# A head's values and gates as one 2x2 block product in seven products instead of eight, with block sums on VectorE and GpSimd

**Trace summary.** How to read it: one execution, slowest core, us unless ns; L and a number is a source line. 1 busy time by engine, 2 the same in 40 slices (tenths; PEclk the granted TensorE clock), 3 DMA queues, 4 the chain that set the end, 5 groups by cost and what they waited for, 6 DMA issues and landing times.

```text
span 878.6 us, 11791 instructions
## 1 busy us (share of the span) xinstructions
PE 840.2 (96%) x4343; PEld 467.3 (53%) x4343; DVE 331.6 (38%) x599; ACT 177.5 (20%) x356; POOL 157.4 (18%) x267
## 2 busy tenths in 40 slices
PE   6999999999999899999999978999899999999996
PEld 5887444444444555455545456864545555545552
DVE  2556765945302422111122087676511112211114
ACT  2010112112102221122121142331222212112112
POOL 0024000000003531122210105201632221112111
PEclk9999999999999999999999989999899999999999
DMA  9989999997568699999999998939889999889994
GB/s 336 386 320 391 376 349 352 365 380 312 219 252 324 266 402 422 421 422 420 422 422 421 414 406 317 377 121 420 345 315 422 419 421 422 363 337 423 421 396 129
DMA packets 70015, 317.29 MB, mean 361 GB/s; under 512 B 10040, under 2 KB 10299, under 8 KB 44367
## 3 DMA queue, kind: packets, MB, share of 16 engines
q1 hardware_dynamic: 62138, 306.52, 86.8%
q0 software_dynamic: 4432, 6.30, 2.3%
q10 hardware_dynamic: 3396, 3.80, 1.4%
HBM read 311.31 MB, written 15.20 MB: 372 GB/s over the span
## 4 chain that ended last, share of the span: by engine, by line
PE 78%; DMA 13%; DVE 3%; SPq 2%; issue 1%; ACT 1%; ACTq 0%; POOL 0%; DVEq 0%; POOLq 0%
PE bank L739 13%; PE bank L919 11%; PE bank L937 11%; PE bank L905 10%; PE bank L780 6%; PE bank L880 6%; DMA part<-outs 3%; PE bank L683 3%; DMA part<-in_moe_w_up 3%; DMA outs<-arena,row_id 2%; DMA ring<-in_ret_w_in 2%; PE bank L1145 2%; DMA turned<-y 2%; PE bank L732 2%; PE bank L1099 1%
## 5 line engine op out<-in xcount | busy, mean ns | idle before, releaser
L1810 DVE TENSOR_TENSOR arena<-bank,arena 128x256 f32<-128x256 f32 x34 | 20.9, 616 | 248.5 <-PE bank L919 248.5
L1579 DVE SCALAR_TENSOR_TENSOR part<-ring,cpad,part 128x1024 f32<-128x1024 f32 x84 | 111.1, 1323 | 3.1 <-DVE part L1579 0.7
L739 PE MATMUL bank<-ring,xnT 128*128 128x512 f32 x256 | 111.2, 592 | 0.0
L905 PE MATMUL bank<-ring,arena 128*64 128x512 f32 x416 | 92.1, 595 | 0.0
L937 PE MATMUL bank<-ring,arena 128*64 128x512 f32 x352 | 80.1, 596 | 1.6 <-issue 1.6
L919 PE MATMUL bank<-ring,arena 128*64 128x256 f32 x704 | 80.3, 381 | 0.2 <-DMA ring<-in_moe_w_up 0.2
L739 PEld LDWEIGHTS bank<-ring,xnT 128*128 128x128 f32 x256 | 48.4, 190 | 59.4 <-issue 59.3
L880 PEld LDWEIGHTS bank<-arena,y 128*128 128x128 f32 x544 | 63.7, 195 | 14.3 <-issue 14.3
L880 PE MATMUL bank<-arena,y 128*128 128x128 f32 x544 | 66.3, 281 | 0.0
L919 PEld LDWEIGHTS bank<-ring,arena 128*64 128x64 f32 x704 | 50.2, 137 | 30.2 <-issue 8.7
L1333 ACT ACTIVATE arena<-bank,modc,scale 128x128 f32<-128x128 f32 x68 | 25.6, 457 | 181.6 <-PE bank L880 181.6
(11 more groups left out here) (345 smaller groups left out, 1071.4 us busy)
## 6 DMA issues: line engine op xcount, KB each, us to landing
ring<-in_w_mod SPq DMA_DIRECT2D x48, 1024.0 KB, 12.0
ring<-in_moe_w_gate SPq DMA_DIRECT2D x48, 1024.0 KB, 15.6
ring<-in_moe_w_down SPq DMA_DIRECT2D x44, 1024.0 KB, 13.7
ring<-in_moe_w_up SPq DMA_DIRECT2D x40, 1024.0 KB, 13.2
ring<-in_ret_w_in SPq DMA_DIRECT2D x24, 1024.0 KB, 7.4
arena<-in_moe_w_down SPq DMA_DIRECT2D x12, 1024.0 KB, 17.5
arena<-in_moe_w_up SPq DMA_DIRECT2D x12, 1024.0 KB, 16.6
arena<-in_moe_w_gate SPq DMA_DIRECT2D x9, 1024.0 KB, 10.6
```

Source lines behind the costliest of these rows:

```text
L739: ins = pe.matmul(pair[tt][:], xnT[:, k, tok(tt)], w[:, k, :], start=(k == 0), stop=(k == KT - 1))
L905: ins = pe.matmul(bank[0][e * 64:(e + 1) * 64, :], xgT[:, k, e * 64:(e + 1) * 64], w(e, k), start=(k == 0), stop=(k == KT - 1))
L1579: ins = dve.scalar_tensor_tensor(o, w[:, k, :], c, o, ALU.mult, ALU.add)
```

**Timings so far.**

| | us |
|---|---|
| median of 3 executions | 876.35 |
| lowest, highest | 876.29, 879.54 |
| profiled execution, its time | 880.3 |
| profiled execution, span of its core | 878.6 |
| PE busy in the span | 840.2 (96%) |
| DVE busy | 331.6 (38%) |
| ACT busy | 177.5 (20%) |
| POOL busy | 157.4 (18%) |
| mean granted TensorE clock | 0.987 |

**Reference program.**

```python
def retention_mixer(xn, pos, w_in, w_out):
    proj = xn @ w_in
    q = proj[..., :D_MODEL].reshape(B, S, RET_HEADS, RET_DK)
    k = proj[..., D_MODEL:2 * D_MODEL].reshape(B, S, RET_HEADS, RET_DK)
    v = proj[..., 2 * D_MODEL:2 * D_MODEL + RET_V].reshape(B, S, RET_HEADS, RET_DV)
    g = proj[..., 2 * D_MODEL + RET_V:]
    ...
    o = retention(q, k, v.astype(jnp.float32))
    mu = jnp.mean(o, axis=-1, keepdims=True)
    var = jnp.mean(jnp.square(o - mu), axis=-1, keepdims=True)
    o = (o - mu) * lax.rsqrt(var + EPS)
    y = (jax.nn.silu(g.astype(jnp.float32)) * o.reshape(B, S, RET_V)).astype(xn.dtype)
    return y @ w_out
```

**Modification.** A head's gates G and values V over the two halves of the width (blocks of 512 of the contraction, here indices 0 and 1) and the two token tiles form a 2x2 by 2x2 block product. Before, it is eight block products of four matmuls each; after, it is seven, in a scheme of Strassen's form with fifteen sums.

- Sums of the input blocks (`xsum`, 128x512 each) are formed once, by GpSimd, in the middle of the rotary sums. They live in the tile of gates `gate[:, 2:4]`.
- For each head VectorE forms `extra = V0 - G0` (128x2048), and GpSimd forms three more differences of weight blocks (128x2048 each), written over the weights in their ring slots, and one sum of results (128x512).
- ScalarE copies two of the products raw; VectorE adds the others to them (six sums of 128x512 for each head, one operand in PSUM). Silu is then applied in place, and the rearrangement that was in the silu's write is now in the gating's read.
- The mod items are spread anew: two behind win item 3, three for each head, and two among the items of the output projection. Slots of win items are released by products, and two expert loads wait for the last product.

```diff
+KEY_MODS = [4, 5]
+HEAD_MODS = [[6 + 3 * h, 7 + 3 * h, 8 + 3 * h] for h in range(RH)]
+OUT_MODS = [18, 19]
...
+STREAM += [("wout", 0), ("wout", 1)] + [("mod", m) for m in OUT_MODS] + [("wout", 2), ("wout", 3)]
...
+            x = [[xnT[:, 4 * f:4 * f + 4, tok(tt)] for f in range(2)] for tt in range(TT)]
+            for hd in range(RH):
...
+                arrived(AT[("win", 5 + 2 * hd)], halves=(0,))
...
+                product(a, x[0][0], w[0][0])
+
+                pe.wait_ge(operand_sums, 1)
+                pe.wait_ge(w_diff, hd + 1)
+                product(c, xsum[0], extra[:])
+                if hd:
+                    turn_head(hd - 1, 0)
+
+                pe.wait_ge(rope_done, 8)
...
+                ins.then_inc(ret_scores, 1)
+                if hd:
+                    turn_head(hd - 1, 1)
+
+                pe.wait_ge(operand_sums, X_SUMS + 4 * hd + 1)
+                pe.wait_ge(raw_act, X_COPIES + 2 * hd + 1)
+                product(a, xsum[1], w[0][0])
+
+                arrived(AT[("win", 4 + 2 * hd)], halves=(1,))
+                pe.wait_ge(raw_act, X_COPIES + 2 * hd + 2)
+                product(c, xsum[3], w[1][1])
+                mod_gather(ms[0])
+
+                pe.wait_ge(operand_sums, X_SUMS + 4 * hd + 2)
+                pe.wait_ge(head_added, ADDS * hd + 1)
+                product(a, xsum[2], w[0][1])
+                mod_gather(ms[1])
+
+                arrived(AT[("win", 5 + 2 * hd)], halves=(1,))
+                pe.wait_ge(inner_ready, 2 * hd + 2)
+                product(bank[6], x[0][1], w[1][0])
+                mod_gather(ms[2])
+
+                pe.wait_ge(head_added, ADDS * hd + 3)
...
+                v = vh[:, hd % 2]
+                pe.matmul(bank[2][:], inner[:, 0:P], v[:, 0, :], start=True, stop=True).then_inc(o_done, 1)
+                pe.matmul(bank[3][:], inner[:, P:SEQ], v[:, 0, :], start=True, stop=False)
+                pe.matmul(bank[3][:], inner[:, SEQ:SEQ + P], v[:, 1, :], start=False, stop=True).then_inc(o_done, 1)
+
+                pe.wait_ge(operand_sums, X_SUMS + 4 * hd + 4)
...
+                product(bank[7], x[1][1], w[0][0])
```

VectorE:

```diff
+            for r in range(4):
...
+                    ins.then_inc(rope_mult, 1)
+                if r == 2:
+                    mod_main(KEY_MODS[0])
+
+            def difference(hd):
...
+                dve.tensor_tensor(extra[:], w[0][1], w[0][0], ALU.subtract).then_inc(w_diff, 1)
...
+            difference(0)
+            mod_main(KEY_MODS[1])
...
+            for hd in range(RH):
...
+                if hd:
+                    gated(hd - 1)
+                mod_main(ms[0])
...
+                dve.wait_ge(ret_scores, hd + 1)
...
+                mod_main(ms[1], (0, 1))
...
+                dve.tensor_tensor(sg[:, 0, :], a[:], sg[:, 1, :], ALU.add).then_inc(head_added, 1)
+                mod_main(ms[1], (2, 3))
...
+                dve.wait_ge(operand_sums, X_SUMS + 4 * hd + 3)
+                dve.tensor_tensor(v[:, 0, :], c[:], v[:, 1, :], ALU.add).then_inc(head_added, 1)
+                mod_store(ms[0])
+                mod_main(ms[2], (0, 1))
...
+                dve.tensor_tensor(v[:, 1, :], a[:], v[:, 1, :], ALU.add).then_inc(head_added, 1)
+                dve.tensor_tensor(sg[:, 0, :], a[:], sg[:, 0, :], ALU.add).then_inc(head_added, 1)
+                mod_main(ms[2], (2, 3))
+                mod_store(ms[1])
...
+                dve.tensor_tensor(sg[:, 1, :], bank[6][:], sg[:, 1, :], ALU.add).then_inc(head_added, 1)
...
+                if hd + 1 < RH:
+                    difference(hd + 1)
...
+                dve.tensor_tensor(sg[:, 0, :], bank[7][:], sg[:, 0, :], ALU.add).then_inc(head_added, 1)
+                mod_store(ms[2])
+            gated(RH - 1)
```

GpSimd:

```diff
+                if n == 3:
...
+                    pool.tensor_tensor(xsum[0], x[1][0], x[1][1], ALU.add).then_inc(operand_sums, 1)
+                    pool.tensor_tensor(xsum[2], x[0][0], x[1][0], ALU.subtract).then_inc(operand_sums, 1)
+                    pool.wait_ge(operand_sums, 1)
+                    pool.tensor_tensor(xsum[1], xsum[0], x[0][0], ALU.subtract).then_inc(operand_sums, 1)
+                    pool.wait_ge(operand_sums, 3)
+                    pool.tensor_tensor(xsum[3], x[0][1], xsum[1], ALU.subtract).then_inc(operand_sums, 1)
+
+            for hd in range(RH):
+                w = blocks(hd)
+                block_in(pool, hd, 1, 1)
+                pool.wait_ge(w_diff, hd + 1)
+                pool.wait_ge(win_done, KEY_PRODUCTS + PRODUCTS * hd + 1)
+                pool.tensor_tensor(w[0][0], w[1][1], extra[:], ALU.subtract).then_inc(operand_sums, 1)
+                pool.tensor_tensor(w[0][1], w[1][1], w[0][1], ALU.subtract).then_inc(operand_sums, 1)
+                v = vh[:, hd % 2, 1, :]
+                pool.wait_ge(raw_act, X_COPIES + 2 * hd + 2)
+                pool.wait_ge(head_added, ADDS * hd + 1)
+                pool.tensor_tensor(v, v, sg[:, 0, :], ALU.add).then_inc(operand_sums, 1)
+                block_in(pool, hd, 1, 0)
+                pool.wait_ge(operand_sums, X_SUMS + 4 * hd + 1)
+                pool.wait_ge(win_done, KEY_PRODUCTS + PRODUCTS * hd + 3)
+                pool.tensor_tensor(w[0][0], w[1][0], w[0][0], ALU.subtract).then_inc(operand_sums, 1)
```

More of the change, by code:

```diff
@@ L102 @@
 STREAM = [("mod", 0), ("mod", 1), ("win", 0), ("win", 1), ("win", 2), ("mod", 2), ("mod", 3)]
[L104 to L117, removed]
+KEY_MODS = [4, 5]
+HEAD_MODS = [[6 + 3 * h, 7 + 3 * h, 8 + 3 * h] for h in range(RH)]
+OUT_MODS = [18, 19]
+STREAM += [("win", EARLY)] + [("mod", m) for m in KEY_MODS]
+for _h in range(RH):
+    STREAM += [("win", 4 + 2 * _h), ("win", 5 + 2 * _h)] + [("mod", m) for m in HEAD_MODS[_h]]
+STREAM += [("wout", 0), ("wout", 1)] + [("mod", m) for m in OUT_MODS] + [("wout", 2), ("wout", 3)]
 N_RET = len(STREAM)
+KEY_PRODUCTS, PRODUCTS = 8, 7
+X_SUMS = 4
+X_COPIES = 2
+ADDS = 6
 IN_RING = -1
@@ L233, in build_kernel @@
                    [gate[:, 2:4, :].rearrange("p t d -> p (t d)"), part[:].rearrange("p t d -> p (t d)")]]
+        xsum = gate[:, 2:4, :].rearrange("p i (k s) -> p i k s", k=KT)
+        xsum = [xsum[:, i // 2, 4 * (i % 2):4 * (i % 2) + 4, :] for i in range(4)]
         yT_late = take(2048).rearrange("p (k s) -> p k s", s=SEQ)
@@ L330, in build_kernel @@
         y_turned, xn_dve, xn_act = sem("y_turned"), sem("xn_dve"), sem("xn_act")
-        scales_ready, rows_copied, vecs_turned, vecs_ready, vecs_in, ffn_added = (
-            sem(n) for n in ("scales_ready", "rows_copied", "vecs_turned", "vecs_ready", "vecs_in", "ffn_added"))
+        scales_ready, rows_copied, vecs_turned, vecs_ready, vecs_in, w_diff = (
+            sem(n) for n in ("scales_ready", "rows_copied", "vecs_turned", "vecs_ready", "vecs_in", "w_diff"))
         mod_step, mod_sum, mod_folded, mod_stored = (
             sem(n) for n in ("mod_step", "mod_sum", "mod_folded", "mod_stored"))
-        win_done, rope_mult, rope_done, v_copied, g_silu = (
-            sem(n) for n in ("win_done", "rope_mult", "rope_done", "v_copied", "g_silu"))
+        win_done, rope_mult, rope_done, head_added, g_silu = (
+            sem(n) for n in ("win_done", "rope_mult", "rope_done", "head_added", "g_silu"))
         ret_scores, inner_ready, o_done, o_var, o_root, o_norm, yh_ready, yh_turned, yT_copied = (
@@ L367, in build_kernel, with blocks, block_in @@
         second_in, first_in = sem("second_in"), sem("first_in")
+        operand_sums = sem("operand_sums")
+        def blocks(hd):
+            v, g = AT[("win", 4 + 2 * hd)], AT[("win", 5 + 2 * hd)]
+            return [[slot(i)[:, 2048 * f:2048 * f + 2048] for i in (g, v)] for f in range(2)]
+        def block_in(eng, hd, f, n):
+            i = AT[("win", 5 + 2 * hd - n)]
+            eng.wait_ge(landed[f][i % RING], 16 * (i // RING + 1))
         class Count:
@@ L441, in released @@
                     s, v = mix_done, 4
+                if kind == "win" and n > EARLY:
+                    hd = (n - 4) // 2
+                    s, v = win_done, KEY_PRODUCTS + PRODUCTS * hd + (5 if n % 2 == 0 else PRODUCTS)
                 sp.wait_ge(s, v)
@@ L491, in _ @@
                     outside_down()
+                    sp.wait_ge(win_done, KEY_PRODUCTS + PRODUCTS * RH)
                     fill(8, 0)
@@ L710, in _ @@
             pe.wait_ge(router_in, 48)
-            for m in [m for r in range(EARLY) for m in ROUND_MODS[r]]:
-                mod_gather(m)
[L713 to L724, removed]
-                    pe.wait_ge(o_norm, 2 * hd)
[L726 to L734, removed]
-                else:
[L737 to L758, removed]
@@ new lines, in _ @@
+            i = AT[("win", EARLY)]
+            w = slot(i).rearrange("p (k n) -> p k n", k=KT)
+            arrived(i)
+            pe.wait_ge(rope_mult, 4)
+            for b in range(2):
+                for f in range(2):
+                    c = (2 * b + f) * P
+                    for k in range(KT):
```

(159 more changed lines are left out.)

41 lines of the change are left out of this document (removed).

**Effect.** The edit cost 4.0% of the run time.

The kernel after takes 912.88 us (median of 4 runs, 910.00 to 914.32) against 877.09 us before: the ratio is 1.040, 95% interval 1.036 to 1.044. It is 36 us slower.

What follows compares the result with a forecast made beforehand. The prediction took TensorE to bound the kernel in the head stage, at full clock. Its terms were 876 - 14 (product saved) + 22 (waits for GpSimd) + 6 (head 0) = 890, taken as 887 us, between 870 and 901.

Steps and rivals of the forecast that it cites:

- The saving of one product in eight: Head stage, eight rounds of values and gates (111.2 us): one product in eight goes, so TensorE's work falls by 13.9 us.
- Who is held: Heads: beside VectorE's passes one GpSimd difference takes up to 12 us, so TensorE waits 5 to 6 us a head, about 22.
- VectorE nearly fills the head: Heads: VectorE gets some 7 us more of sums per head, on 20 of 30, so overlap with GpSimd is the rule.
- Head 0: about 6 us: Head 0: input sums push back the rotary sums and the second product waits for VectorE's difference, some 6 us more.
- VectorE gives GpSimd room while it waits itself: Heads: VectorE's own waits leave GpSimd room, so the forecast is taken as 887 us instead of the sum of 890.
- Nothing behind the stage absorbs it: Behind the head stage: the experts start by that much earlier or later, and nothing is expected to absorb the change.

**Why the prediction was right on the direction and wrong on the size.**

The forecast was 887 us, slower by 11, range 870 to 901; the time was 912.9, slower by 36, outside the range.

**The main cause of the outcome.** While GpSimd forms a difference of weight blocks, reading SBUF, a VectorE operation with both inputs in SBUF that comes meanwhile stands still until the difference ends; so does the first pass over each modulation item, with one large input in SBUF. Over the head stage that kept VectorE busy for 36.7 us more (153.8 against 117.1 with the differences cut away), and TensorE waited for VectorE. With the twelve differences cut to 16 columns the kernel took 881.7 us; with memsets of the same tiles in their place, 880.4. Both leave the products with other numbers.

**The saving of one product in eight, 13.9 us.** Nearly right: with the differences cut and a gathering moved, at a granted clock of 0.98, TensorE's busy time in the head stage was 11.9 us lower than before (129.04 against 140.95).

**Who is held: the step that failed.** The prediction took a GpSimd operation of 128x256 that took 1.70 instead of 0.72 us beside VectorE's passes, and scaled it by that ratio: a difference up to 12 us, TensorE waiting for GpSimd for about 22 us. The differences took 4.5 to 5.7 us, and TensorE waited for GpSimd for 0.4 us in all. The rows it rested on were rightly read as contention and wrongly as a slower rate. The traces show turns taken: the engine that has begun keeps the way until its instruction ends. The small operation waited out the rest of one pass of 1.28 us (0.72 + about 1), which is a wait and no ratio; beside VectorE's difference of 2.28 us, in the kernel after, the same small sum took 2.70. A large one has the way for some 4.5 us, and VectorE waits. That the same row showed four passes at 5.93 instead of 5.1 us was the hint. With the differences cut in quarters both sides show: the longest pass fell from 5.4 to 2.3 us, a quarter of the second difference took 2.09 us where 128x512 takes 1.26 alone, and the kernel took 900.9 us.

The Trainium skill states this rule in "SBUF — State Buffer", section "Who interferes with whom": a VectorE instruction with two SBUF inputs contends with a GpSimd instruction that reads SBUF and not with one that only writes it, and the one that comes second is blocked until the other's instruction has ended. The traces agree in each part: four modulation passes took 12.63 us beside differences and 5.25 beside memsets, and an addition with one input in PSUM took its usual 0.68 beside a difference.

**"VectorE nearly fills the head."** Right, and more important than it was made. With twelve such GpSimd operations added to the kernel before, VectorE was held for 38.7 us and the time rose by 7.4 us only; it had 48.4 us to spare in the head stage. The new scheme's differences, its sums and some holding by GpSimd's smaller sums raise VectorE's busy time from 94.8 to 117.0 us and leave 21. The holding by the large differences costs 31 us there. That the smaller idle time is the reason is likely and not shown, as the new scheme also ties TensorE's products to VectorE's sums. VectorE's own work also eats the saving by itself: with the differences cut away, TensorE still stood for 15.6 us of the stage, and the kernel was 4.4 us slower than before.

**Head 0: about 6 us, for the second product's wait on VectorE's difference.** The size was too small and the place was another. That difference was ready at 85.5 us; TensorE stood for 9.6 us ahead of head 0, at the gathering of a modulation item which the change puts before the first product and which the prediction passed over. With the gathering alone moved behind head 0's scores the kernel took 912.8 us, no less, since GpSimd's first differences then held the same VectorE passes (14.29 us for four instead of 6.05); with the differences cut as well it was worth about 8 us (873.7 in a single execution against 881.7).

**The clock: missing from the sum.** The sum had no term for it. The mean granted clock in the head stage was 0.87, against 0.99 before; it fell to 1.2 GHz while TensorE stood, and the same instructions took 142.2 us instead of the 129.0 with the differences cut and the gathering moved. So the sum reads -11.9 (work) + 34.8 (idle time, 37.1 against 2.3) + 13.1 (clock) = +36.0 us, against the 36.1 measured for the stage.

**"VectorE gives GpSimd room while it waits itself", 3 us back.** Wrong way round, with the step above: it is VectorE that was held, for 36.7 us.

**Nothing behind the stage absorbs it.** Nearly right: 36.1 us were lost in the stage and 33.5 in the span.

What stays open: the 9 us for which TensorE still waits with the differences cut and the gathering moved. Those waits are for VectorE in that trace; no run took VectorE's own additions away one by one. Nor did any run look further into the pass with one large input in SBUF, which a memset holds as well.

**What to carry to other kernels.**

Work moved to an idle GpSimd is not free for VectorE: count the time of every GpSimd instruction that reads SBUF as time lost to VectorE operations with both inputs in SBUF, look in the trace whether others are held as well, and compare the sum with VectorE's idle time in that stage, not with GpSimd's. An operation that is stretched in a trace may have waited for one instruction of the other engine: look when that one ended before you scale by a ratio. And a stall of the bounding engine can cost more than its length when its clock falls with it: here 34.8 us of added idle time came with 13.1 us of lower clock.

**What the runs showed of the hardware that was not expected.**

- One large GpSimd instruction holds a VectorE operation for its whole length: up to 5.4 us for a pass of 1.28 us. In pieces of 128x512 the two take turns (a pass takes 2.3 us at most, a piece 1.26 to 2.26 us).
- Not only operations with two inputs in SBUF are held: a pass over 128x1024 with one (TENSOR_SCALAR, 0.75 us elsewhere) took 3.80 and 4.40 us beside differences, and 1.95 beside a memset.
- Memsets of 128x2048 on GpSimd (1.8 us each) leave VectorE's operations with two SBUF inputs at their length: four passes took 5.25 us beside three of them.
- With 37.1 us of idle time in stretches of up to 9.6 us, TensorE's mean granted clock over the 179 us of the stage was 0.87, which cost 13.1 us beside the idle time itself.
